# A hybrid two-layer decoder: output projection inside the last RWKV rounds, norm sums on VectorE, gate rows after the projections

### What is the reference?

```
mod = silu(c) @ w_mod[layer] + b_mod[layer]        # 6 x 1024
h = rms_norm(x) * (1 + scale1) + shift1
x = x + gate1 * mixer(h)
h = rms_norm(x) * (1 + scale2) + shift2
x = x + gate2 * (relu(h @ w_up) ** 2 @ w_down)     # 1024 -> 4096 -> 1024
```

### Which lines change?

1. *Output projection of layer 1.* Its 64 products are made in the RWKV rounds 5 to 8 as banks come free (`LAST_BANKS`, `LAST_FILLS`, `last_products`, `early_last`, `closing`): 10 in round 5, 2 in round 6, 23 in round 7's first half, five in its second half, nine in round 8, fifteen behind the last pair's gating. SP fetches the four chunks of `rwkv_w_o` together into places of their own (`last_w`) once the projections are done, and the first product waits for all four.
2. *Late blocks 20 to 23* are fetched from the projections' end on into `late_ring` and summed by DVE in round 7, two steps in a slot (`late_steps`).
3. *Norms 1 to 3.* DVE adds up the squares (`square_sum`), one operation of 128 x 512 for each tile but the first; PE makes one product (`norm_sum`). For `norm(2)` squares of six tiles and five sums move into MLP 0. Modulation sums of o0 are split around `norm_sum`; 16 sums move from unit 31 to unit 16 of MLP 0.
4. *Start.* `between` comes after all four projections of pair 0. ACT copies the gate rows in the preparation of pair 0 behind the squares of q and k (`copy_gates`); DVE and the head sums wait for them there; the head sums of pair 0 move from slot 9 to slot 4.
5. *First modulation sums.* DVE takes block 7 and PE block 6.

```diff
+LAST_BANKS = (7, 6, 1, 2, 3, 0, 5, 4)
+LAST_FILLS = {5: [0] * 5 + [1] * 9, 6: [0] * 7 + [1] * 7, 7: [2] * 9 + [1] * 5}
-VEC_BLOCKS, START_SUMS = (0, 2, 3, 5, 6), (1, 0, 4, 2, 3, 7, 5, 6)
+VEC_BLOCKS, START_SUMS = (0, 2, 3, 5, 7), (1, 0, 4, 2, 3, 6, 5, 7)
...
             sp.wait_ge(proj_out, 4 + 4 * GDN_PAIRS + 3 * RWKV_PAIRS)
-            stream("o1", view(I["rwkv_w_o"][0]), 1, wrings[1])
+            for c in range(4):
+                sp.dma_start(last_w[c], view(I["rwkv_w_o"][0])[:, :, c * 256:(c + 1) * 256]).then_inc(w_landed[0], 16)
...
-            def norm_sums(idx):
-                for k in range(KT):
-                    pe.wait_ge(sq_ready, (idx - 1) * KT + k + 1)
-                    m = mm(PS[:, 7, :], ones, sq[:, k % 2], k == 0, k == KT - 1)
-                    m.then_inc(sq_used, 1)
+            def norm_sum(idx):
+                pe.wait_ge(sq_used, idx * (KT - 1))
+                mm(PS[:, 7, :], ones, rs[:, 1]).then_inc(ss_out, 1)
...
+            def last_products(tiles, ks):
+                pe.wait_ge(w_landed[0], 16 * (2 + 4))
+                for k in ks:
+                    for t in tiles:
+                        pe.wait_ge(mix_ready, GDN_PAIRS + k + 1)
+                        if k == 0 and t < 2:
+                            pe.wait_ge(proj_act, 20 + 6 * (RWKV_PAIRS - 1) + 2 + t)
+                        if k == KT - 1:
+                            pe.wait_ge(tile_taken, 4 + 8)
+                        m = mm(PS[:, LAST_BANKS[t], :], last_w[t // 2][:, k, t % 2 * P:(t % 2 + 1) * P], hT[:, k],
+                               k == 0, k == KT - 1)
+                        if k == KT - 1:
+                            m.then_inc(tile_out, 1)
+                        yield
+
+            def early_last(m):
+                if m == 5:
+                    yield from last_products((0, 1), range(5))
+                if m == 6:
+                    yield from last_products((0, 1), (5,))
+                if m == 7:
+                    yield from last_products((2, 3, 4), range(6))
+                    yield from last_products(range(5), (6,))
...
-                for _ in range(2 * KT):
+                for _ in range((2 if rw else 4) * KT):
                     next(products)
                 between()
...
-                    tail = project(m + 3, base, srcs, late) if more else iter(())
-                    second_half(m, base, rw, count, lambda k: [next(tail, None) for _ in range(k)])
+                    tail = project(m + 3, base, srcs, late) if more else closing if m == count - 1 else iter(())
+                    second_half(m, base, rw, count, lambda k: [next(tail, None) for _ in range(min(k, 2) if rw and m == count - 1 else k)])
                 first_half(count, base, rw, count, sums, lambda k: None, FILLS)
+                for _ in closing:
+                    pass
...
-            pairs(RWKV_PAIRS, GDN_PAIRS, True, rwkv_sums, [xr, xk, xv], loras_ready, lambda m: iter(()))
-            stream("o1", hT, 4, 1, wrings[1])
-            mod_sums(macc1, 8, 6, 5)
-            norm_sums(3)
+            pairs(RWKV_PAIRS, GDN_PAIRS, True, rwkv_sums, [xr, xk, xv], loras_ready, early_last,
+                  itertools.chain(last_products((5,), range(7)), last_products((6,), range(7))))
+            for _ in last_products(range(7), (7,)):
+                pass
+            for _ in last_products((7,), range(KT)):
+                pass
+            pe.wait_ge(tile_taken, 4 + 8 + 2)
+            mod_sums(macc3, KT, 6, 6)
+            norm_sum(3)
...
+            def square_sum(idx, k):
+                dve.wait_ge(sq_ready, (idx - 1) * KT + k + 1)
+                do.tell(tt(rs[:, 1], sq[:, 0] if k == 1 else rs[:, 1], sq[:, k % 2], ALU.add),
+                        sq_used, (idx - 1) * (KT - 1) + k)
...
+                preps = PREPS[rw] if m + 2 < count else [2] * 14 if rw else LATE_PREPS[m]
...
+            hooks[21] = [lambda: square_sum(2, 1)]
+            for v, ks in ((25, (2, 3)), (29, (4, 5))):
+                hooks[v] = [lambda k=k: square_sum(2, k) for k in ks]
             mlp(0, hooks)
+            square_sum(2, KT - 2)
+            square_sum(2, KT - 1)
...
                     do.tell(fn(sq[:, j], x, ACT.Square), head_sq, i * 2 + j + 1)
+                if i == 0:
+                    copy_gates()
                 act.preload_act_table_set(LN_TABLE)
...
                 if n == 20:
+                    pool.wait_ge(proj_out, 4 + 4 * GDN_PAIRS + 3 * RWKV_PAIRS)
+                if n == 24:
                     pool.wait_ge(mix_ready, GDN_PAIRS + RWKV_PAIRS)
```

More of the change, by code:

```diff
@@ L8 @@
+import itertools
 from contextlib import ExitStack
@@ L235, in build @@
         assert PREP_AT + 8704 <= BROW_AT + 4 * S
-        wrings = [place(17408, 2, KT, 256), place(33376, 2, KT, 256)]
+        wrings = [place(17408, 2, KT, 256), None]
+        last_w = [place(at, KT, 256) for at in (33376, 35424, 0, 2048)]
+        late_ring = [place(PAIR_END + j * 2048, KT, 256) for j in range(2)]
+        macc3 = place(KT * S, D)
         cursor[0] = 0
@@ L943, in tile, with stream @@
                 return m
-            def stream(name, src, n, rows, wring, ready=None):
+            def stream(name, src, wring, idx, after):
                 b, t0 = BLK[name], TIL[name]
[L947 to L961, removed]
-                            mm(PS[0:1, 7, 0:1], ones1[:], ones1[:]).then_inc(w_used, 1)
+                for c in range(4):
+                    slot = c % 2
+                    pe.wait_ge(w_landed[slot], ((b + c) // 2 + 1) * 16)
+                    for mt in range(2):
+                        t = 2 * c + mt
+                        pe.wait_ge(tile_taken, t0 + t + 1)
+                        tile(t % 4, src, True, True, 0, slot, mt, None, wring).then_inc(tile_out, 1)
+                    mm(PS[0:1, 7, 0:1], ones1[:], ones1[:]).then_inc(w_used, 1)
+                for j, (acc, ready) in enumerate(after):
+                    mod_sums(acc, KT, ready, 5 - j)
+                    if j == 0:
+                        norm_sum(idx)
             def unit(u):
@@ L1667, in rsqrt, with squares @@
                 do.tell(fn(o, o, ACT.Exp, scale=-0.5), sem_, value)
-            def norm(idx):
-                if idx:
-                    act.preload_act_table_set(LN_TABLE)
-                for k in range(KT if idx else 0):
+            def squares(idx, first, last):
+                for k in range(first, last):
                     j = DOWN_TILES[k] if idx == 2 else k
@@ L1675, in norm @@
                         act.wait_ge(x_done, k + 1)
[L1676 removed]
+                    else:
                         act.wait_ge(tile_taken, 4 + (8 if idx == 3 else 0) + k + 1)
                     if k >= 2:
[L1679 removed]
+                        act.wait_ge(sq_used, (idx - 1) * (KT - 1) + max(k - 2, 1))
                     do.tell(fn(sq[:, k % 2], xT[:, j], ACT.Square), sq_ready, (idx - 1) * KT + k + 1)
+            def norm(idx, done=0):
                 if idx:
[L1682 removed]
+                    if not done:
+                        act.preload_act_table_set(LN_TABLE)
+                    squares(idx, done, KT)
+                    act.wait_ge(ss_out, idx)
                     rsqrt(rs[:, 0], PS[:, 7, :], 1.0 / D, eps6, rstd_ready, idx + 1)
@@ L1765, in gdn_copy, with copy_gates @@
                 do.tell(fn(cb[:, j, 3:3 + S], PS[:, 6 + j % 2, :], ACT.Copy), proj_act, pair_ * 5 + j + 1)
+            def copy_gates():
+                for p in range(GDN_PAIRS):
+                    act.wait_ge(rows_bc, p + 1)
+                    do(fn(Grow[:, p], PS[:, 2 * (p % 3), :], ACT.Copy))
+                    ins = fn(Brow[:, p], PS[:, 2 * (p % 3) + 1, :], ACT.Copy)
+                    if p in (0, GDN_PAIRS - 1):
+                        do.tell(ins, gates_ready, 1 if p == 0 else 2)
+                    else:
+                        do(ins)
             def gdn_prepare(i):
@@ L1904, in mlp @@
                         if (v - UP_UNITS) % 4 == 3:
+                            q = (v - UP_UNITS) // 4
+                            if layer == 0 and q:
+                                if q == 1:
+                                    act.preload_act_table_set(LN_TABLE)
+                                squares(2, 2 * q - 2, 2 * q)
                             first_product(u)
@@ L1916, in _ @@
             mlp(0)
-            norm(2)
+            norm(2, KT - 2)
             act.wait_ge(lora_out, 1)
```

100 lines of the change are left out of this document (52 added, 48 removed).

### Where does the old version spend its time?

The page is one execution under the profiler, slowest core; times in us unless marked ns, Lnnn a source line. Parts: engine busy times, 40 slices in busy tenths (PEclk is TensorE's granted clock), DMA queues, the critical chain, the costliest instruction groups (busy, mean ns, idle before and its releaser), DMA issues.

```text
span 2109.3 us, 38523 instructions
## 1 busy us (share of the span) xinstructions
PE 1940.0 (92%) x16313; PEld 1375.9 (65%) x16313; DVE 1225.8 (58%) x2181; ACT 517.0 (25%) x898; POOL 37.1 (2%) x48
## 2 busy tenths in 40 slices
PE   7898887876889999999999999999976989999998
PEld 6355555434448887888736666666664468888887
DVE  5355645437566878777464455655562357556663
ACT  3232213445222332000212223223222033320000
POOL 0000000000000000000000000000000000000000
PEclk7899998978999999999899999999997999999999
DMA  9111010011253665343111111010100514233222
GB/s 304 35 47 32 12 34 27 21 60 40 80 160 101 185 174 160 110 137 102 47 32 40 30 32 35 25 34 15 42 2 27 173 49 132 80 87 90 84 84 76
DMA packets 216851, 160.16 MB, mean 76 GB/s; under 512 B 12008, under 2 KB 205163, under 8 KB 216684
## 3 DMA queue, kind: packets, MB, share of 16 engines
q1 hardware_dynamic: 205804, 115.80, 19.5%
q0 software_dynamic: 10880, 41.95, 6.0%
HBM read 155.62 MB, written 2.10 MB: 75 GB/s over the span
## 4 chain that ended last, share of the span: by engine, by line
PE 82%; DVE 9%; ACT 5%; issue 2%; DMA 1%; SPq 1%; DVEq 0%; ACTq 0%
PE PS L503 82%; DVE arena L1196 1%; ACT arena L1870 1%; ACT hT L1689 1%; DMA arena<-in_w_mod_dram 1%; ACT arena L1884 1%; SPq L396 0%; DVE arena L1209 0%; ACT L1667 0%; DVE soft L1392 0%; DVE arena L1202 0%; DVE arena L1275 0%; DMA arena<-in_w_in_dram 0%; DVE arena L1286 0%; DVE arena L1635 0%
## 5 line engine op out<-in xcount | busy, mean ns | idle before, releaser
L503 PE MATMUL PS<-arena 64*64 64x64 f32 (+5 forms) x12440 | 1200.4, 280 | 97.2 <-DVE arena L1209 24.6
L503 PEld LDWEIGHTS PS<-arena 64*64 64x64 f32 (+2 forms) x12440 | 875.5, 151 | 448.1 <-issue 269.9
L503 PE MATMUL PS<-hT,arena 128*128 128x256 f32 (+3 forms) x1904 | 561.7, 449 | 30.4 <-ACT hT L1689 14.7
L503 PEld LDWEIGHTS PS<-hT,arena 128*128 128x128 f32 (+2 forms) x1904 | 361.4, 193 | 181.7 <-issue 126.0
L1477 DVE TENSOR_TENSOR arena<-arena,PS 128x256 f32<-128x256 f32 x280 | 117.8, 421 | 129.9 <-PE PS L503 124.5
L1912 ACT ACTIVATE arena<-arena 128x256 f32<-128x256 f32 x128 | 53.3, 417 | 256.6 <-DVE arena L1477 256.6
L1898 ACT ACTIVATE arena<-PS 128x256 f32<-128x256 f32 x40 | 15.4, 385 | 391.8 <-PE PS L503 391.8
L1089 DVE SCALAR_TENSOR_TENSOR arena<-arena,cond 128x256 f32<-128x256 f32 x216 | 104.7, 485 | 7.7
L1444 DVE TENSOR_TENSOR arena<-arena 128x512 f32<-128x512 f32 x64 | 44.3, 692 | 85.2 <-PE PS L503 82.2
L1209 DVE SCALAR_TENSOR_TENSOR arena<-arena,PS 128x64 f32<-128x64 f32 x84 | 23.6, 281 | 95.8 <-PE PS L503 94.3
L503 PE MATMUL PS<-sq,cst 128*128 128x512 f32 x136 | 72.6, 639 | 5.6 <-DVE sq L1630 4.0
(11 more groups left out here) (262 smaller groups left out, 1290.8 us busy)
## 6 DMA issues: line engine op xcount, KB each, us to landing
arena<-in_w_mod_dram POOLq DMA_DIRECT2D x40, 1024.0 KB, 6.8
arena<-in_w_up_dram SPq DMA_DIRECT2D x128, 256.0 KB, 4.5
arena<-in_w_down_dram SPq DMA_DIRECT2D x128, 256.0 KB, 3.8
arena<-in_w_mod_dram SPq DMA_DIRECT2D x8, 1024.0 KB, 12.1
arena<-in_w_in_dram SPq DMA_DIRECT2D x16, 512.0 KB, 3.9
arena<-in_w_out_dram SPq DMA_DIRECT2D x4, 1024.0 KB, 6.3
arena<-in_rwkv_w_r_dram SPq DMA_DIRECT2D x8, 512.0 KB, 4.2
arena<-in_rwkv_w_k_dram SPq DMA_DIRECT2D x8, 512.0 KB, 4.2
```

Of the source, the lines that this page charges most:

```text
L503: return pe.matmul(o, l, r, start=first, stop=last)
```

### How long did it take before?

| | us |
|---|---|
| median of 3 runs | 2114.8 (2114.75 to 2115.11) |
| profiled execution | 2111.39 |
| its span, first to last instruction | 2109.3 |
| PE busy | 1940.0 |
| DVE busy | 1225.8 |
| ACT busy | 517.0 |

### Faster or slower?

The edit saved 2.5% of the run time.

| | before | after |
|---|---|---|
| median of the runs | 2114.95 (4 runs, 2114.75 to 2116.52) | 2063.08 (4 runs, 2060.8 to 2066.09) |
| profiled execution, span | 2111.39, 2109.3 | 2064.23, 2062.4 |
| PE busy | 1940.0 | 1918.0 |

The ratio is 0.975, with a 95% interval of 0.9731 to 0.977: 52 us faster by the medians, 47 by the two profiled executions. Forecast were 2064 and a range of 2050 to 2081.

What follows compares the result with a forecast made beforehand. TensorE, busy 92% of the span, bounds the kernel but idles in rounds 5 to 8. Savings of 30.6 + 9.5 + 8.0 + 3.8 - 1 = 50.9 us give 2064 us; range 2050 to 2081 for eight in ten.

Steps and rivals of the forecast that it cites:

- T0 to the MLP: From the end of the last group sum (T0) to layer 1's MLP: 78.6 us becomes 29.0, 49.6 less.
- Round 7: First half, with 23 products and four late blocks: 29.7 us against 17.2, +12.5 (bounds +8 and +16).
- Round 5: First half: ten products cost some 3.5 us, three fifths hidden, plus 2 us of stall for the weights.
- Round 6: Two output projection products where TensorE has gaps: +1 us (0 to 1.8).
- I call it even: Round 7's second half: products delay the group sum by 1.7 us, the high clock gives back about 1.0 + 0.9.
- Norm 1: From tile 7's gating to the first MLP: MLP start at 615.8 instead of 623.90, 8.0 us less (6 to 9).
- the start: Start of the DeltaNet part: first work on pair 0 at 114.4 instead of 123.78, 9.5 us less (7 to 13.5).
- a charge of 1 us for the square sums: Layer 0's MLP: five square sums of 0.7 us on VectorE cost 1 us (0 to 3.6).
- Norm 2: From the last gating to layer 1's first matmul: start at 1041.1 instead of 1044.98, 3.8 us less (2 to 5).
- Hidden better: Rival, chance 0.20: rounds 5 to 7 cost less, no stall, start keeps the high clock; 64 us gained, 2051.
- Products in series: Rival, chance 0.12: each of 35 products in the rounds delays a walk matmul by its full 0.875 us; 2082.
- Slower than before: Rival, chance 0.03: TensorE stays at its low level in these rounds, a product costs 1.75 us; 2122.

Runs made afterwards that it cites:

- the first experiment: The kernel after, with the wait on the last pair's gating in slot 3 of round 8 left out: ratio 0.9726 to the kernel before, median 2057.9 us.
- the later slots: The first experiment's kernel with round 5's ten products in its last five slots and round 6's from slot 10: ratio 0.9698 to the kernel before, median 2053.6 us.

### Why was the prediction right, step by step?

*The bound.* Right: TensorE is 93% busy after, and the gain came by both ways that the prediction names. Of the 47 us, 25 are idle time of TensorE that is gone and 22 are less busy time. Of these, 19 are the norm matmuls that VectorE's additions replace: the pages have 72.6 us for those that read `sq` before and 48.9 after, and 2.1 and 6.6 for those that read `rs`.

*T0 to the MLP: wrong by 9.2 us.* The step "Nine products then fill the 5.5 us wait from T0 for the last pair" failed. I followed which products exist and not what stands ahead of them in PE's program: round 8 runs through `first_half`, with its wait for the gating. With that wait gone the step gives 28.7 for 29.0, so its other terms (24 products, one norm matmul, 4.5 us to the MLP) held.

*Round 7: right in size, wrong in its split.* Forecast +12.5, measured +10.9. I had VectorE's blocks as the bound of the last five slots (1.6 us each) and 0.9 us of waiting for blocks. TensorE sets all 14, but for a wait of 1.04 us in slot 3 for the gating of pair 6: a slot with two products takes 2.24 us on the average (2.17 and 2.30 in turn), not 2.15, and one with a single product 1.37. The second product of a slot thus costs 0.87, as in a long run. The walk matmul takes 0.5 us of a slot, where I had 0.4.

*Round 5: mis-sized.* Forecast 3.5 for the products and 2 for the stall, in all 5.5; measured +9.7, of which the stall 2.4 (three other profiles with the same products and blocks: +7.4, +7.4 and +9.0). The forecast took the price from rounds with projections, over their last slots. But here five of the products stood in slots that the inverse fills, and the first of them behind a transfer, after which the clock was at its low level (the first product's two records take 2.08 us). Placed late they cost about what the forecast said. How much of the excess is the slots and how much the clock no run separates. The weights took 20.9 us from the projections' end, where I had 20.2; the 338 GB/s of the earlier trace rows alone give 18.6 for 6.3 MB, and the prediction doesn't say where the other 1.6 come from.

*Round 6 and the second halves.* Round 6's walk takes 2.6 us more, where I had 1; in four other profiles with the same products there it is 1.1. The second halves of rounds 5 to 7 together take 0.6 us less, so "I call it even" held for round 7's.

*Norm 1 and the start: right.* Norm 1 gives 7.8 for 8.0: the last gating is followed by two sums of 1.47 us together and one matmul, from whose start it is 5.8 us to the MLP. In four other profiles of the same code it gives 6.0; in the one with the start undone the norm matmul is at the low level there (2.08 for 1.13). No run undoes the norms by themselves. At the start the row for pair 0's first matmul (123.78) now reads:

```profile
84.82 11.07 PE L510 MATMUL PS<-arena,cst 8*128 8x512 f32 x16
95.82 6.72 PE L510 MATMUL PS<-hT,arena 128*128 128x512 f32 x8
102.37 1.88 PE L510 MATMUL PS<-sq,cst 128*128 128x512 f32 x4
...
115.47 0.76 PE L510 MATMUL PS<-arena 64*64 64x128 f32 x10 [0.92 <-DVE arena L1379]
```

Each step is within 1.1 us of its forecast (spreading done at 96.1, sums at 101.3, first work at 114.4), and the spreading matmuls did fall to the low clock, as in the earlier trace rows: it is 0.50 from 89.0 to 95.9. They start 14.1 us later than before, which is what the two projections take, so the swap of blocks 6 and 7 changed nothing, as forecast.

*MLP 0: a part not priced.* The front part lists "16 sums move from unit 31 to unit 16", and the forecast had only a charge of 1 us for the square sums. The move gives 7 us alone by the trace and 5 by the medians, and part of it is the clock, which the three profiles of the start alone had high with the sums still in unit 31 (3.5 us or more). The rows that say so were in the trace of before: a wait of 4.44 us at the middle of the MLP, and 10.7 us of sums and products at its end. The MLP's slices show a clock of 9 in the earlier trace rows, and I left it at that.

*Norm 2: 1.5 us for 3.8,* counted from the last gating to layer 1's first matmul (9.5 us against 11.0). "The 16 modulation sums fit into the wait" failed: they take 6.8 us at the low clock, and 3.6 at the high one. In the first experiment they took 5.7, and norm 2 gave 2.8.

*Rivals.* "Hidden better" was near for the later slots, not for the change. "Products in series" is near for round 5 as placed (7 us for ten, where all in series are 8.8) and for TensorE's share of round 7. "Slower than before" was far off: round 7 runs at clock 1.00. The Trainium skill has, in "TensorE: Matmul & The Clock Gate", section "What's actually happening", that the slow level is the default and activity releases it. Round 7 agrees: 0.64 with 8.1 us of matmul in 17.2, 1.00 with 26.4 in 27.8.

### What carries over to other kernels?

When work is moved to fill a wait, read the engine's program from the point where the wait begins: the first instruction that waits holds up all that was meant to fill it. Price every moved instruction, the smallest groups too, and look for a wait at the place where it goes and for the clock at the place it leaves. Spread fills by what the slot already holds and by when their data lands, not evenly; and judge an edit of a few us by the time between fixed instructions in the stretch it touches, beside the median.

### What did the runs show of the hardware?

*The same code at another clock.* Up to the end of the attention the program is the same in the kernel after and in the first experiment. Windows of both, first the kernel after:

```profile
440.00:500.00 60.00, 44.07 (x155) 23.77 (x155) 33.19 (x87) 27.53 (x58) 0.00 (x0) 0.80 0.11 35
```

```profile
440.00:500.00 60.00, 44.95 (x130) 23.56 (x128) 28.08 (x73) 25.64 (x52) 0.00 (x0) 0.69 0.11 35
```

In the same 60 us the second is at a clock of 0.69, not 0.80, has done 73 VectorE operations instead of 87, and is 5.9 us later at the first output projection. Three of the profiles have this longer stretch, and all the others of the changed kernel and its variants don't. Of the start of a kernel the Trainium skill says, in "TensorE: Matmul & The Clock Gate", section "What's actually happening", that the same kernel shows different numbers of slow matmuls from run to run; the traces show such a difference in the middle of the program too. What decides between them no run here shows.

*Few-column matmuls.* Sixteen modulation sums take 3.63 us at the high clock and 6.83 at the low one. After norm 2's wait of 2.70 us and one norm matmul all sixteen ran at the low level in the kernel after. In the first experiment, after the same wait, they took 5.71, so the first of them still ran at the high one.
